# Steps and decays of a state space branch computed beside the projections of another branch

### Which function is being tuned?

```python
dt = jax.nn.softplus(dt.reshape(b, L, 2, SSD_HEADS) + dt_bias)
a = -jnp.exp(a_log)
dta = dt * a
a_cs = jnp.cumsum(dta, axis=-1)                      # within chunks of 128 tokens
decay_states = jnp.exp(a_cs[..., -1:] - a_cs)
state_decay_out = jnp.exp(a_cs)
```

### What does the change do?

The `dec_*` stage and its barrier are gone. Its operations are dealt out by three tables to the token tiles of the NA projections; each operation stands on its engine at the end of that tile's own work, and all its PSUM results go to bank 7, one after the other. The transposes of these projections then use bank 6 alone. The cumulative sums are two matmuls of 256 columns and the totals one of 512 columns, instead of 32 of 16 and 16 of 32. The parameter loads stand at the start of the NA projections. To make room, NA's gated output `N.Y` is two buffers of 128 columns instead of one of 512, with one more wait in `na_pool`. `dec_act` and `dec_dve` keep their operations, dealt out in the same way as `dec_pe`.

```diff
...
+    N.Y = [A.alloc([128, NT, 128], BF16) for _ in range(2)]
...
+def tr_bank(c, dec, p):
+    return c.bank(6 if dec else 6 + p % 2).bitcast(BF16)
+
+
 def prep_pe(c, e, P, u):
+    dec = u % 2 == 1
     for tt in range(NT + 2):
         T = u * NT + tt
         if tt < NT:
@@ -483,13 +496,17 @@
                                  start=(k == 0), stop=(k == 7))
                 if j >= 1:
                     t.then_inc(c.q_mm, 1)
+            if dec:
+                dec_pe(c, e, u // 2, tt)
         if tt >= 2:
             p = tt - 2
             e.wait_ge(c.q_rb, T - 1)
-            if p >= 2:
+            if dec and p >= 1:
+                e.wait_ge(c.q_cp, T - 2)
+            elif p >= 2:
                 e.wait_ge(c.q_cp, T - 3)
             for h in range(8):
-                t = e.transpose(c.bank(6 + p % 2).bitcast(BF16)[:, h * 128:(h + 1) * 128],
+                t = e.transpose(tr_bank(c, dec, p)[:, h * 128:(h + 1) * 128],
                                 P.rb[p % 3][:, h * 128:(h + 1) * 128], c.ident)
             t.then_inc(c.q_tr, 1)
...
             e.activation(out=P.G[:, tt, :], in_=c.bank(5), func=AF.Silu).then_inc(c.q_g, 1)
+            if u % 2 == 1:
+                dec_act(c, e, u // 2, tt)
         if tt >= 2:
             p = tt - 2
             e.wait_ge(c.q_tr, T - 1)
             e.activation(out=P.qkT[:, :, p * 128:(p + 1) * 128],
-                         in_=c.bank(6 + p % 2).bitcast(BF16).rearrange("p (h t) -> p h t", t=128), func=AF.Copy).then_inc(c.q_cp, 1)
+                         in_=tr_bank(c, u % 2 == 1, p).rearrange("p (h t) -> p h t", t=128), func=AF.Copy).then_inc(c.q_cp, 1)
...
+        if not rope and tt < NT:
+            dec_dve(c, e, u // 2, tt)
...
+        if hh >= 4 and hh % 2 == 0 and i4 == 0:
+            e.wait_ge(c.n_tr, l * 16 + 4 * (hh // 2 - 1))
...
+DEC_AT_PE = {1: ("cw",), 2: ("dt0",), 3: ("dt",), 6: ("cs",), 7: ("tot",), 8: ("T0",), 9: ("T1",), 10: ("T2",), 11: ("T3",),
+             12: ("W0",), 13: ("W1",)}
+DEC_AT_ACT = {0: ("ea",), 4: ("abs", "exp", "ln"), 6: ("cs", "lnd"), 7: ("tot", "dcb", "dout"), 8: ("T0",), 9: ("T1",),
+              10: ("dend", "T2"), 11: ("T3",), 12: ("W0",), 13: ("W1",)}
+DEC_AT_DVE = {0: ("dsum",), 1: ("nega",), 2: ("cwT", "b0", "r0", "s0", "b1"), 3: ("r1", "s1", "b2", "s2"), 4: ("v",),
+              5: ("dt", "dta", "dtc"), 7: ("w", "hi", "w1"), 8: ("mid", "w2", "lo", "dend"), 11: ("cXd",), 12: ("c0", "d0"),
+              13: ("c1", "d1"), 14: ("c2",)}
+
+
+def dec_pe(c, e, l, tt):
+    S, P7 = c.S, c.bank(7)
+    from_dve = lambda name: e.wait_ge(c.p_dve, step(l, DEC_DVE, name))
+    from_act = lambda name: e.wait_ge(c.p_act, step(l, DEC_ACT, name))
+    for name in DEC_AT_PE.get(tt, ()):
+        if name == "cw":
+            e.wait_ge(c.p_par, 16 * 6 * (l + 1))
+            for j in range(12):
+                t = e.transpose(P7[:, j * 6:(j + 1) * 6], S.cw6[0:6, j * 128:(j + 1) * 128], c.identf[0:6, 0:6])
+        elif name[0:2] == "dt":
+            if name == "dt0":
+                e.wait_ge(c.w_dt, 16 * (l + 1))
+                from_dve("cwT")
+            for i in range(8) if name == "dt0" else range(8, NT):
+                for k in range(8):
+                    t = e.matmul(P7[:, i * 32:(i + 1) * 32], c.hdnT[:, k, i * 128:(i + 1) * 128], S.Wdt[:, k, :],
+                                 start=(k == 0), stop=(k == 7), skip_group_check=True)
+        elif name == "cs":
+
+            from_dve("dta")
+            for d in range(2):
+                t = e.matmul(P7[:, d * 256:(d + 1) * 256].rearrange("p (t h) -> p t h", h=16), c.U if d == 0 else c.Ur,
+                             S.dta[:, :, d * 16:(d + 1) * 16], skip_group_check=True)
+        elif name == "tot":
+            from_act("cs")
+            t = e.matmul(P7.rearrange("p (t h) -> p t h", h=32), c.onesf, S.dta)
+        elif name[0] == "T":
+            q = int(name[1])
+            from_act("tot" if q == 0 else "T%d" % (q - 1))
+            for j in range(4):
+                t = e.transpose(P7[0:32, j * 128:(j + 1) * 128], S.cs[:, q * 4 + j, :], c.identf)
+        else:
+            b = int(name[1])
+            from_act("T3" if b == 0 else "W0")
+            from_dve("lo")
+            e.wait_ge(c.p_wt, 2 * (l + 1))
+            for j in range(8):
+                t = e.transpose(P7.bitcast(BF16)[:, j * 128:(j + 1) * 128], S.Wt[:, b * 8 + j, :], c.ident)
+        if name != "dt0":
+            t.then_inc(c.p_mm, 1)
+
+
...
+def dec_act(c, e, l, tt):
...
+    t3 = lambda ap: ap.rearrange("p (t h) -> p t h", h=32)
+    for name in DEC_AT_ACT.get(tt, ()):
+        if name == "ea":
+            e.wait_ge(c.p_par, 16 * 6 * (l + 1))
+            e.activation(out=S.alog, in_=S.alog, func=AF.Exp).then_inc(c.p_act, 1)
+        elif name == "abs":
+            from_dve("v")
+            e.activation(out=S.tmp3, in_=S.v, func=AF.Abs).then_inc(c.p_act, 1)
...
         na_pe(c, e, l)
         n += 1
         barrier(c, e, n)
-        dec_pe(c, e, l)
-        n += 1
-        barrier(c, e, n)
         cv_pe(c, e, l)
         n += 1
...
         e.memset(c.N.V[:, :, :, 64:65], 1.0).then_inc(c.q_one, 1)
+        dec_pool(c, e, l)
         prep_pool(c, e, c.N, 2 * l + 1, False)
...
-        barrier(c, e, n)
-        dec_pool(c, e, l)
         n += 1
         barrier(c, e, n)
...
         na_par_sp(c, e, l)
+        dec_sp(c, e, l)
         n += 1
         barrier(c, e, n)
         na_sp(c, e, l)
-        n += 1
-        barrier(c, e, n)
-        dec_sp(c, e, l)
         n += 1
         barrier(c, e, n)
```

More of the change, by code:

```diff
@@ L236, in place @@
     A.release(m)
+    S = c.S = Ctx()
+    S.dout = A.alloc([128, NT, 32], F32)
+    S.coef = A.alloc([128, NT, 16], F32)
+    S.wT = A.alloc([128, NT, 128], BF16)
+    mt = A.mark()
+    S.dt, S.dcb, S.cXd = [A.alloc([128, NT, 32], F32) for _ in range(3)]
+    S.dsum = A.alloc([128, 16], F32)
+    S.cwT = A.alloc([128, 12, 6], F32)
+    S.cbb = A.alloc([128, 1536], BF16)
+    md = A.mark()
     N = c.N = Ctx()
@@ L241, in place @@
     N.G = A.alloc([128, NT, 512], BF16)
-    N.Y = A.alloc([128, NT, 512], BF16)
     N.wqk = A.alloc([128, 128], F32)
@@ L245, in place @@
     prep_tiles(N, False)
+    S.Wdt = A.alloc([128, 8, 32], BF16)
+    S.dtb, S.alog, S.dsk = [A.alloc([128, 32], F32) for _ in range(3)]
+    T5 = A.alloc([128, 5 * 512], F32)
+    S.dta, S.v, S.dend, S.tmp3, S.cs = [T5[:, i * 512:(i + 1) * 512].rearrange("p (t h) -> p t h", h=32) for i in range(5)]
+    S.cw6 = T5[:, 1024:2560]
+    S.Wt = A.alloc([128, NT, 128], BF16)
+    S.csP = [T5[:, 1024:2048].bitcast(BF16).rearrange("p (t c) -> p t c", c=128),
+             T5[:, 0:1024].bitcast(BF16).rearrange("p (t c) -> p t c", c=128), S.Wt]
+    mq = A.mark()
+    S.cb3 = A.alloc([128, 1536], F32)
+    S.cbp = A.alloc([128, 1536], BF16)
+    A.release(mq)
+    S.csT = A.alloc([128, NT, 128], F32)
     A.release(mp)
+    N.Y = [A.alloc([128, NT, 128], BF16) for _ in range(2)]
     N.tab = [A.alloc([128, NA_NCLS * 128], F32) for _ in range(2)]
@@ L252, in place @@
     N.yst = [A.alloc([128, 512], BF16) for _ in range(2)]
[L253 to L258, removed]
+    A.release(md)
     S.G = A.alloc([128, 2 * NT, 128], BF16)
@@ L261, in place @@
     mm = A.mark()
[L262 to L265, removed]
     S.BT = [A.alloc([128, L], BF16) for _ in range(2)]
@@ L268, in place @@
     mc = A.mark()
[L269 to L278, removed]
     S.pre = [A.alloc([128, L + 4], BF16) for _ in range(2)]
@@ L816, in na_pe @@
             for j in range(4):
-                t = e.transpose(c.psb[:, j * 128:(j + 1) * 128], N.Y[:, qb * 4 + j, j4 * 128:(j4 + 1) * 128], c.ident)
+                t = e.transpose(c.psb[:, j * 128:(j + 1) * 128], N.Y[j4 % 2][:, qb * 4 + j, :], c.ident)
             t.then_inc(c.n_tr, 1)
@@ L880, in na_pool @@
         hh, i4 = q // 4, q % 4 * 4
+        if hh >= 4 and hh % 2 == 0 and i4 == 0:
+            e.wait_ge(c.n_tr, l * 16 + 4 * (hh // 2 - 1))
         e.wait_ge(c.n_Y, l * NGR + q + 1)
-        e.tensor_tensor(out=N.Y[:, i4:i4 + 4, hh * 64:(hh + 1) * 64], in0=N.t4[q % 2], in1=N.G[:, i4:i4 + 4, hh * 64:(hh + 1) * 64],
+        e.tensor_tensor(out=N.Y[hh // 2 % 2][:, i4:i4 + 4, (hh % 2) * 64:(hh % 2) * 64 + 64], in0=N.t4[q % 2], in1=N.G[:, i4:i4 + 4, hh * 64:(hh + 1) * 64],
                         op=ALU.mult).then_inc(c.n_G, 1)
@@ L917 @@
 DEC_PE = ("cw", "dt", "cs", "tot", "T0", "T1", "T2", "T3", "W0", "W1")
-DEC_DVE = ("dsum", "nega", "cwT", "v", "b0", "r0", "s0", "b1", "r1", "s1", "b2", "s2", "dt", "dta", "dtc", "w",
+DEC_DVE = ("dsum", "nega", "cwT", "b0", "r0", "s0", "b1", "r1", "s1", "b2", "s2", "v", "dt", "dta", "dtc", "w",
            "hi", "w1", "mid", "w2", "lo", "dend", "cXd", "c0", "d0", "c1", "d1", "c2")
-DEC_ACT = ("ea", "abs", "exp", "ln", "cs", "lnd", "tot", "dcb", "dout", "dend", "T0", "T1", "T2", "T3", "W0", "W1")
+DEC_ACT = ("ea", "abs", "exp", "ln", "cs", "lnd", "tot", "dcb", "dout", "T0", "T1", "dend", "T2", "T3", "W0", "W1")
 def step(l, table, name):
```

(178 more changed lines are left out.)

### What does the profiler show before the change?

How to read it: one execution, slowest core, us unless ns; L and a number is a source line. 1 busy time by engine, 2 the same in 40 slices (tenths; PEclk the granted TensorE clock), 3 DMA queues, 4 the chain that set the end, 5 groups by cost and what they waited for, 6 DMA issues and landing times.

```text
span 2931.7 us, 49453 instructions; the slowest of 8 cores (2917.4 to 2931.7 us)
## 1 busy us (share of the span) xinstructions
PE 2196.2 (75%) x16296; PEld 1206.8 (41%) x16432; DVE 1285.2 (44%) x1810; ACT 1487.9 (51%) x2051; POOL 931.7 (32%) x810
## 2 busy tenths in 40 slices
PE   1486999896757995358856879989788579933898
PEld 1233666444544552023322346654355436400333
DVE  1353444446752000467733534544477310024775
ACT  3334999445632432446632359983466233324553
POOL 0286101352110001556634841114422000034664
PEclk9998999995557997569987989999855589955899
DMA  8001200004202336866642030000122034387674
GB/s 178 30 1 23 44 11 11 5 1 105 82 27 24 65 113 185 290 197 199 197 104 44 1 60 11 9 11 4 50 82 70 12 31 92 132 225 253 214 237 152
DMA packets 181416, 262.42 MB, mean 90 GB/s; under 512 B 43426, under 2 KB 122274, under 8 KB 179124
## 3 DMA queue, kind: packets, MB, share of 16 engines
q1 hardware_dynamic: 130932, 227.14, 23.8%
q0 software_dynamic: 50240, 32.12, 8.5%
HBM read 215.04 MB, written 76.28 MB: 99 GB/s over the span
## 4 chain that ended last, share of the span: by engine, by line
PE 52%; POOL 10%; DVE 10%; issue 10%; DMA 8%; ACT 7%; POOLq 2%; SPq 1%; DVEq 0%; ACTq 0%; another core or an unknown queue 0%; PEldq 0%
PE psall L647 9%; PE psall L482 8%; PE psall L1136 6%; PE psall L634 5%; PE psall L1498 5%; DMA arena<-xs_d 4%; POOL arena L571 4%; PE psall L1245 4%; PE psall L787 3%; PE psall L1164 3%; POOL arena L561 2%; PE psall L806 2%; POOLq L378 2%; DVE arena L863 2%; POOL arena L1349 1%
## 5 line engine op out<-in xcount | busy, mean ns | idle before, releaser
L482 PE MATMUL psall<-arena 128*128 128x512 bf16 x1996 | 455.4, 385 | 108.8 <-SPq L378 69.0
L680 ACT ACTIVATE arena<-psall 128x1024 bf16<-128x1024 f32 x512 | 476.3, 1054 | 16.5 <-PE psall L634 15.4
L482 PEld LDWEIGHTS psall<-arena 128*128 128x128 bf16 x2048 | 199.6, 99 | 344.9 <-issue 122.3
L647 PE MATMUL psall<-arena 128*128 128x129 bf16 x4096 | 333.7, 223 | 10.0 <-DVE arena L707 5.4
L647 PEld LDWEIGHTS psall<-arena 128*128 128x128 bf16 x4096 | 236.5, 98 | 137.1 <-issue 132.5
L1498 PE MATMUL psall<-arena 128*128 128x512 bf16 x1008 | 244.4, 385 | 30.3 <-DVE arena L1585 26.1
L863 DVE TENSOR_TENSOR arena<-arena 128x640 bf16<-128x640 f32 (+1 forms) x256 | 216.6, 869 | 93.1 <-ACT arena L838 89.3
L787 PE MATMUL psall<-arena 64*128 64x128 bf16 x1216 | 174.5, 305 | 51.9 <-ACT arena L838 49.3
L838 ACT ACTIVATE arena<-psall 128x640 f32<-128x640 f32 (+1 forms) x256 | 170.9, 676 | 83.7 <-PE psall L787 55.9
L571 POOL TENSOR_TENSOR arena<-arena 128x16 f32<-128x16 f32 x64 | 208.8, 3263 | 9.8 <-POOL arena L568 0.4
L634 PE MATMUL psall<-arena 64*128 64x512 bf16 x1024 | 202.4, 388 | 7.6 <-ACT arena L680 4.7
(11 more groups left out here) (206 smaller groups left out, 3638.4 us busy)
## 6 DMA issues: line engine op xcount, KB each, us to landing
arena<-xs_d SPq DMA_DIRECT2D x92, 512.0 KB, 5.5
arena<-x SPq DMA_DIRECT2D x48, 512.0 KB, 5.9
arena<-na_tab SPq DMA_DIRECT2D x16, 1344.0 KB, 6.3
arena<-w_in POOLq DMA_DIRECT2D x20, 1024.0 KB, 25.1
xs_d<-arena SPq DMA_DIRECT2D x64, 256.0 KB, 2.4
sz_d<-arena SPq DMA_DIRECT2D x64, 256.0 KB, 2.0
s_d<-arena SPq DMA_DIRECT2D x64, 256.0 KB, 3.5
arena<-s_d SPq DMA_DIRECT2D x64, 256.0 KB, 4.9
```

Of the source, the lines that this page charges most:

```text
L482: t = e.matmul(out, c.hdnT[:, k, tt * 128:(tt + 1) * 128], c.W8[:, k, j * 512:(j + 1) * 512], start=(k == 0), stop=(k == 7))
L647: t = e.matmul(c.bank(4 + bk)[:, off:off + 129], D.Pt[i % 3][:, a * 128:(a + 1) * 128], D.V[:, kt, h, :], start=(kt == 0 and off == 0), st ...
L680: e.activation(out=D.Pt[i % 3], in_=c.psall[:, (i % 2) * 1024:(i % 2 + 1) * 1024], func=AF.Exp).then_inc(c.a_P, 1)
```

### What were the times without the change?

| | us |
|---|---|
| time, median of 3 runs (range) | 2935.31 (2935.0 to 2942.16) |
| profiled execution, its own time | 2933.38 |
| profiled execution, span of its slowest core (0) | 2931.7 |
| spans of the eight cores | 2917.4 to 2931.7 |
| PE, ACT, DVE, POOL busy | 2196.2, 1487.9, 1285.2, 931.7 |

### Did it help?

New time over old: 0.9619, so faster.

| | before | after |
|---|---|---|
| time of undisturbed runs, us | 2935.0 to 2942.16 | 2820.97 and 2830.17 |
| ratio, 95% interval | | 0.9619 (0.957 to 0.9668) |
| span of the slowest core in the profiled execution, us | 2931.7 | 2819.2 |
| mean span of the eight cores, us | 2925.6 | 2812.0 |

The ratio makes the gain about 112 us.

What follows compares the result with a forecast made beforehand. The stage that goes was taken as bound by hand-offs, the projections by PE. Per layer 63.7 us go and 14.2 come back, 49.5 saved, 99 us in all, so 2836 us, range 2818 to 2858.

Steps and rivals of the forecast that it cites:

- the whole stage counts, 63.7 us in each layer: Steps and decays, between two barriers: all of it lies on the path, so 127 us go over both layers.
- a chain of hand-offs, with PE in short bursts: Steps and decays: bound by hand-offs between engines, 63.7 us from first parameter load to the convolution's first operation.
- PE's added work counts in full and the other engines' work doesn't: NA projections: PE sets the pace with 7.07 us per token tile; other engines count only beyond their gaps (DVE's 3.21 us).
- the way to a slower kernel: Projections: in-order queues and one transpose bank cost some 5 us in each of 16 tiles, about 2968 us; slower: 0.03.
- this work takes 14.2 us a layer: Projections: PE's added transposes, step projection, sums and totals together take 14.2 us a layer, less at a higher clock.
- the forecast gain of 99 us: Whole kernel: 63.7 - 14.2 = 49.5 us saved a layer, 99 us in all.
- the merged products: Projections: merged fp32 sums and totals at 0.24 us per 128 columns, two passes, about 1.9 us each.

### Why was the prediction right, and which term was off?

**The main cause.** The gain is the stage of steps and decays leaving the path: it took 64 us a layer, PE being busy for 30.55 of them, and beside the projections the same work costs 9 us a layer. Measured on all cores, 128.1 us of stage went and the projections grew by 18.0, which is 110 of the 113.6 us by which the mean span fell. With the new code run in a stage of its own the kernel was 1.15% faster than before, not 3.8%, and that stage took 50 us a layer; the position removes 41 of these.

**That the whole stage counts, 63.7 us in each layer.** Right: the mean of the eight cores was 64.1 and 64.0, and NA and the convolution, now next to each other, kept their lengths to within 1.5 us. The picture of the stage as a chain of hand-offs, with PE in short bursts, fits only part of it: for 22.35 us PE worked in one piece, mostly on 48 small fp32 products for the cumulative sums and the totals.

**That PE's added work counts in full and the other engines' work doesn't.** Right, and shown by a dose: with the step projection made three times over, PE's 6.4 us more a layer lengthened the projections by 6.4 and 7.0 us. In the change itself PE's busy time in the projections rose from 120.18 to 129.34 us (slowest core, second layer), as much as the stage grew. VectorE's long splits ran on without a gap into its next normalisation, and PE kept its pace. Of the waits for the new steps one held PE, for 0.46 us; the single transpose bank added 1.31 us at the end of the stage, where PE waited for VectorE before too. ScalarE loaded a function table eleven times in the stage at 1.28 us each, and PE didn't wait for that either. So the way to a slower kernel, queues that hold up each other in every tile, didn't occur.

**That this work takes 14.2 us a layer.** This term was too large; the projections grew by 9.2 and 8.8 us. The prediction took the durations of the instructions from the stage that went, "a little less if PE's clock is higher there". But in that stage PE's granted clock was 0.50 in the stretches of its fp32 work (1.2 GHz), and in the projections it is 1.00 (2.4 GHz). With the new code run in a stage of its own, the same merged instructions took 2.05 us for the sums and 2.05 for the totals, and beside the projections 1.03 and 1.02. Four fp32 transposes took 1.01 and 0.60, and 0.44 by their starts there. The step projection, 128 instructions of 32 columns, changed little, 3.60 to 3.34 us, although it too had run at 0.50: its cost did not follow the clock. The Trainium skill, on the page "TensorE: Matmul & The Clock Gate" (section "What's actually happening"), describes these two levels, with the slow one as the default that activity releases. This case's rows agree on the levels, 0.50 in the stage that went and 1.00 beside dense matmuls; but in that stage 22.35 us of PE's work without a gap, all fp32, released nothing, and the clock stayed at 0.50. The mis-sized term is worth 2 x 5.2 = 10.4 of the 13 us by which the forecast gain of 99 us fell short of 112. The other 3 us lie in differences of other stages between two executions, which are smaller than their spread over the cores; what they come from was not settled. With the measured 18.0 us put in for the forecast 2 x 14.2 the prediction's own sum gives 2825.6 us, midway between the measured 2820.97 and 2830.17. That the range held all the same is owed to its width: its lower end, 2818, lies 3 us under the faster run.

**What merging has in it.** The prediction counted the merged products only as work of PE, so its sum holds their gain without naming it. They are nearly a third of the gain: with only the 32 + 16 small products merged in the old stage the kernel took 2905.55 us, a ratio of 0.9883, and with the small products put back beside the projections 2858.43 us (a single run). Merged or not, the position brought about 80 us, and merging about 33. The small products were not free of the clock either: put back, they were expected to add 8.7 us a layer, at half their old time, and added 12.5 to 13, since PE's granted clock fell to 0.50 among them and the next tile was slower too.

### What carries over to other kernels?

A stage in which the engines mostly wait for each other was worth its whole length here (64 us a layer), because its steps could be dealt out over a stage that one engine fills: what came back was that engine's share alone, 9 us. A dose on it (repeat the added work, see whether the stage grows by as much) shows whether that holds in another kernel. Price such work at the clock of the stage that it moves to, and not by the rows of the stage that it leaves: look at the granted clock of both first, and don't halve everything, since the step projection hardly gained. And gather small products before moving them: 64 narrow fp32 instructions among dense matmuls cost more here than their own time.

### What did the runs show of the hardware that wasn't expected?

PE's granted clock fell from 1.00 to 0.50 without any idle time of PE in the profile. With the small products put back beside the projections it did so in the middle of 64 small fp32 instructions of 16 columns, which took 8.4 to 11.4 us over the cores and layers (half of the 13.9 us they took at 0.50 would be 7.0), and the fall lasted into the next token tile, whose 32 matmuls took 8.48 us instead of 6.91. The kernel before shows the other side of it: through 22.35 us of small fp32 products and fp32 transposes without a gap the clock stayed at 0.50, on all eight cores and in both layers. With the step projection made three times over, each half of it, 192 instructions of 32 columns in bf16 over 4.8 us, didn't lower the clock; it was 1.00 through both:

```profile
1965.20:1970.00 4.80, 4.80 (x192) 4.80 (x193) 4.44 (x5) 0.23 (x1) 4.19 (x1) 1.00 0.02 3
1977.40:1982.20 4.80, 4.80 (x194) 4.80 (x193) 4.63 (x4) 0.60 (x1) 4.64 (x2) 1.00 0.01 3
```

What in the small fp32 products makes the difference, their type, their width or the length of the run, wasn't tried.
